# Staging the sample states ahead of their transposes, and a new order of the pool work in a token mixer

**Profiler page.** The page is one execution under the profiler, slowest core; times in us unless marked ns, Lnnn a source line. Parts: engine busy times, 40 slices in busy tenths (PEclk is TensorE's granted clock), DMA queues, the critical chain, the costliest instruction groups (busy, mean ns, idle before and its releaser), DMA issues.

```text
span 1327.8 us, 19769 instructions; the slowest of 8 cores (1321.1 to 1327.8 us)
## 1 busy us (share of the span) xinstructions
PE 1217.6 (92%) x6916; PEld 633.8 (48%) x6916; DVE 594.2 (45%) x933; ACT 324.2 (24%) x713; POOL 155.3 (12%) x277
## 2 busy tenths in 40 slices
PE   3799999999999999777999877999999999999993
PEld 1345445445454444555766643444454454444441
DVE  2354344343443546544555432453443443444476
ACT  3432111111111115543443424421111111111132
POOL 2200000000000001421232230100000000000023
PEclk9899999999999999979999987999999999999997
DMA  9940702405005070600000067006006031040033
GB/s 175 241 79 17 95 0 28 69 1 66 7 1 72 1 96 1 96 3 17 1 1 1 2 93 116 0 17 96 1 5 92 1 48 24 1 72 1 1 128 143
DMA packets 45041, 63.37 MB, mean 48 GB/s; under 512 B 4191, under 2 KB 32863, under 8 KB 44944
## 3 DMA queue, kind: packets, MB, share of 16 engines
q0 software_dynamic: 36528, 41.03, 22.2%
q1 hardware_dynamic: 8416, 21.08, 4.7%
HBM read 93.63 MB, written 9.50 MB: 78 GB/s over the span
## 4 chain that ended last, share of the span: by engine, by line
PE 82%; DMA 6%; ACT 4%; issue 4%; DVE 3%; POOL 1%; ACTq 0%; DVEq 0%; SPq 0%; POOLq 0%
PE ps L437 47%; PE ps L467 23%; PE ps L509 5%; DMA ring<-ffn_up 3%; PE ps L687 2%; PE ps L531 2%; ACT hT L376 2%; DMA xres<-xp 1%; PE ps L372 1%; DMA ring<-w_in 1%; ACT hp L342 1%; DVE tbuf L643 1%; DVE xres L474 0%; POOL scr L571 0%; DMA yp<-scr 0%
## 5 line engine op out<-in xcount | busy, mean ns | idle before, releaser
L437 PE MATMUL ps<-hT,ring 128*128 128x512 bf16 (+1 forms) x3520 | 693.4, 351 | 21.3 <-ACT hT L376 9.0
L437 PEld LDWEIGHTS ps<-hT,ring 128*128 128x128 bf16 x3520 | 321.2, 99 | 372.9 <-issue 40.7
L445 DVE TENSOR_TENSOR scr<-scr,ps 128x512 bf16<-128x512 f32 (+1 forms) x220 | 133.6, 607 | 530.1 <-PE ps L437 466.7
L467 PE MATMUL ps<-ring,scr 128*128 128x512 bf16 x1496 | 359.5, 380 | 7.8 <-DVE xres L474 7.8
L443 ACT ACTIVATE scr<-ps 128x512 f32<-128x512 f32 (+1 forms) x220 | 117.0, 532 | 782.0 <-PE ps L437 775.3
L474 DVE SCALAR_TENSOR_TENSOR xres<-ps,xres 128x512 f32<-128x512 f32 x408 | 276.1, 689 | 51.4 <-PE ps L467 44.9
L467 PEld LDWEIGHTS ps<-ring,scr 128*128 128x128 bf16 x1496 | 143.6, 98 | 171.8 <-issue 13.5
L509 PE MATMUL ps<-hT,ring 128*128 128x256 bf16 (+1 forms) x864 | 98.6, 275 | 8.3 <-ACT scr L632 8.3
L509 PEld LDWEIGHTS ps<-hT,ring 128*128 128x128 bf16 x864 | 82.9, 101 | 21.6 <-issue 10.1
L342 ACT ACTIVATE hp<-xres 128x1024 bf16<-128x1024 f32 x68 | 71.0, 1047 | 23.1 <-DMA xres<-xp 15.8
L253 POOL DMA_DIRECT2D ring<-ffn_gate x12 | 11.1, 928 | 500.6 <-PE ps L437 491.4
(11 more groups left out here) (76 smaller groups left out, 344.8 us busy)
## 6 DMA issues: line engine op xcount, KB each, us to landing
xres<-xp SPq DMA_DIRECT2D x16, 512.0 KB, 11.3
ring<-ffn_gate POOLq DMA_DIRECT2D x8, 1024.0 KB, 13.8
ring<-ffn_up POOLq DMA_DIRECT2D x8, 1024.0 KB, 19.2
ring<-ffn_down POOLq DMA_DIRECT2D x8, 1024.0 KB, 16.5
ring<-w_in POOLq DMA_DIRECT2D x4, 1024.0 KB, 13.8
yp<-ost SPq DMA_DIRECT2D x8, 512.0 KB, 2.7
yp<-scr SPq DMA_DIRECT2D x8, 512.0 KB, 2.7
ring<-ffn_gate POOLq DMA_DIRECT2D x4, 768.0 KB, 11.4
```

Source lines behind the costliest of these rows:

```text
L437: ins = e.matmul(ps[bank][:, 0:N], lhsT=ring_gu(slot)[:, kc, jj * 128:(jj + 1) * 128], rhs=hT[:, kc, tok0:tok0 + N], start=(kc == 0), stop ...
L445: P.op("dve", lambda e: e.tensor_tensor(out=aT[:, buf, jj, 0:N], in0=sg[:, sk, 0:N], in1=ps[ub][:, 0:N], op=ALU.mult), reads=[("sg", sk), ...
L467: ins = e.matmul(ps[db][:, 0:512], lhsT=aT[:, buf, jj, ti * 128:(ti + 1) * 128], rhs=ring_dn(ds)[:, jj, dh * 512:(dh + 1) * 512], start=(j ...
```

**Starting point.**

| | before |
|---|---|
| lowest time of the runs | 1330.47 us |
| profiled execution, its own time | 1329.39 us |
| profiled execution, span of the slowest core | 1327.8 us |
| PE busy | 1217.6 us (92%) |
| DVE busy | 594.2 us (45%) |
| ACT busy | 324.2 us (24%) |
| POOL busy | 155.3 us (12%) |

**Reference program.**

```python
def layer_step(x, conv_hist, pool_hist, p0, ...):
    x = x + 0.5 * swiglu(rmsnorm(x, norm_ffn1), ffn1_gate, ffn1_up, ffn1_down)
    h = rmsnorm(x, norm_mix)
    proj = h @ w_in                      # D_MODEL 1024 -> gb, gc, u, p of 512 each
    ...
    conv_out, new_conv = short_conv(gc * u, conv_hist, conv_w)      # 3 taps
    y_conv = gb * conv_out
    y_pool, new_pool = multi_scale_pool(p, pool_hist, p0, pool_w, pool_scale)  # means over 2/4/8/16
    x = x + jnp.concatenate([y_conv, y_pool], axis=-1) @ w_out
    x = x + 0.5 * swiglu(rmsnorm(x, norm_ffn2), ffn2_gate, ffn2_up, ffn2_down)
    return rmsnorm(x, norm_final), new_conv, new_pool
```

**Modification.** The sample states' staging copies (ScalarE) are taken out of the functions that transpose them, get a buffer each for the pool states (in buffers of the mixer that are free by then), and are put at the head of the work that is interleaved into the first item of the second feed-forward. In the mixer, `mix_pool_mm(g - 1)` moves to the head of group g (from g = 2), `mix_pool_win(0)` moves behind the third column of group 0, `mix_pool_fin(0)` and `mix_pool_mm(0)` move into group 1 ahead of `mix_pool_win(1)`, and `prompt_state_out` moves from the end of group 7 to the second column of group 8.

```diff
--- before.py
+++ after.py
@@ -744,15 +744,25 @@
         out_dmas.append(P.op("sp", lambda e: e.dma_start(out=npp[:, :], in_=sp_in[0:15, 0, :]),
                              reads=[("sp_in",)], dma=True))
 
+    def stq_buf(h, gi):
+        if h == 0:
+            return vext[:, gi // 2, (gi % 2) * 128:(gi % 2) * 128 + 120]
+        base = Bsb2 if gi < 2 else tbuf2
+        return base[:, (gi % 2) * 128:(gi % 2) * 128 + 120]
+    STQ_IDS = [("stq", h, gi) for h in range(2) for gi in range(4)]
+
     def sample_state_out_seq():
-        seq = []
-
-        def conv_part():
+        stage, fin_ = [], []
+
+        def conv_stage():
             for i in range(4):
                 ve = vexts[:, i, :].rearrange("p (s e) -> p s e", s=SSEQ)
                 P.op("act", lambda e, ve=ve, i=i: e.activation(
                     out=stgc[:, i, :].rearrange("p (s e) -> p s e", s=SSEQ), in_=ve[:, :, 8:10], func=AF.Copy),
                     reads=[("vexts", i)], writes=[("stgc", i)])
+
+        def conv_fin():
+            for i in range(4):
                 P.op("pe", lambda e, i=i: e.transpose(out=ps[7][0:32, i * 128:(i + 1) * 128], in_=stgc[:, i, :],
                                                       identity=idf[:, :]),
                      reads=[("stgc", i), ("idf",)], writes=[("ps", 7)])
@@ -760,19 +770,23 @@
                  reads=[("ps", 7)], writes=[("sp_in",)])
             out_dmas.append(P.op("sp", lambda e: e.dma_start(out=ncs[:, :], in_=sp_in[0:32, 0, :]),
                                  reads=[("sp_in",)], dma=True))
-        seq.append(conv_part)
+        stage.append(conv_stage)
+        fin_.append(conv_fin)
         for h in range(2):
-            def pool_part(h=h):
+            def pool_stage(h=h):
+                for gi in range(4):
+                    pe_ = pexts[:, gi, :].rearrange("p (s e) -> p s e", s=SSEQ)
+                    P.op("act", lambda e, pe_=pe_, gi=gi: e.activation(
+                        out=stq_buf(h, gi).rearrange("p (s e) -> p s e", s=8),
+                        in_=pe_[:, h * 8:(h + 1) * 8, 8:23], func=AF.Copy),
+                        reads=[("pexts", gi)], writes=[("stq", h, gi)])
+
+            def pool_fin(h=h):
                 bank = 7 if h == 0 else 6
                 for gi in range(4):
-                    pe_ = pexts[:, gi, :].rearrange("p (s e) -> p s e", s=SSEQ)
-                    P.op("act", lambda e, pe_=pe_: e.activation(
-                        out=stgp[:, 0:120].rearrange("p (s e) -> p s e", s=8),
-                        in_=pe_[:, h * 8:(h + 1) * 8, 8:23], func=AF.Copy),
-                        reads=[("pexts", gi)], writes=[("stgp",)])
                     P.op("pe", lambda e, gi=gi: e.transpose(
-                        out=ps[bank][0:120, gi * 128:(gi + 1) * 128], in_=stgp[:, 0:120], identity=idf[:, :]),
-                        reads=[("stgp",), ("idf",)], writes=[("ps", bank)])
+                        out=ps[bank][0:120, gi * 128:(gi + 1) * 128], in_=stq_buf(h, gi), identity=idf[:, :]),
+                        reads=[("stq", h, gi), ("idf",)], writes=[("ps", bank)])
                 P.op("act", lambda e: e.activation(out=sp_in[0:120, h, :], in_=ps[bank][0:120, 0:512],
                                                    func=AF.Copy),
                      reads=[("ps", bank)], writes=[("sp_in",)])
@@ -780,8 +794,9 @@
                     out_dmas.append(P.op("sp", lambda e: e.dma_start(out=nps.rearrange("(h r) c -> r h c", r=120),
                                                                      in_=sp_in[:, :, :]),
                                          reads=[("sp_in",)], dma=True))
-            seq.append(pool_part)
-        return seq
+            stage.append(pool_stage)
+            fin_.append(pool_fin)
+        return stage, fin_
 
     fin_cnt = [0]
 
@@ -893,26 +908,31 @@
         if g == 2:
             assert not late_norm
             mixer_phase2_setup()
+        if g >= 2:
+            mix_pool_mm(g - 1)
         for i in range(4):
             mix_conv(g, i)
             if g < 2:
                 for _ in range(late_per_slot):
                     if late_norm:
                         late_norm.pop(0)()
-            if i == 0:
+            if g == 0:
+                if i == 2:
+                    mix_pool_win(0)
+            elif i == 0:
+                if g == 1:
+                    mix_pool_fin(0)
+                    mix_pool_mm(0)
                 mix_pool_win(g)
-                if g > 0:
-                    mix_pool_mm(g - 1)
                 if g == 8:
                     load_ffn_block(2, 0, parts="g", slots=ffn2_slots(0))
-            if i == 1:
-                if g > 0:
-                    mix_wout(g - 1)
+            if i == 1 and g > 0:
+                mix_wout(g - 1)
                 mix_pool_fin(g)
             for c in trickle.get((g, i), []):
                 c()
-        if g == 7:
-            prompt_state_out()
+            if g == 8 and i == 1:
+                prompt_state_out()
         if g == 8:
             load_ffn_block(2, 0, parts="ud", slots=ffn2_slots(0))
             load_ffn_block(2, 1, parts="g", slots=ffn2_slots(1))
@@ -921,6 +941,7 @@
     P.alias(FFN_SCR_IDS + [("ost", 1)], MIX_SCR_IDS)
     P.alias([("ost", 0)], [("F", gi_) for gi_ in range(4)])
     P.alias([("hp", 3)], [("sc_in",)])
+    P.alias(STQ_IDS, [("vext", 0), ("vext", 1), ("Bsb2",), ("tbuf2",)])
     nhp[0] = 4
     tb_banks[0] = [7, 6]
     load_ffn_block(2, 1, parts="ud", slots=ffn2_slots(1))
@@ -938,7 +959,8 @@
     pre2 = {}
     for g in range(1, len(FG)):
         pre2[(0, g - 1)] = norm_seq(FG[g][2])
-    pre2[(0, 0)] = merge(pre2[(0, 0)], sample_state_out_seq())
+    so_stage, so_fin = sample_state_out_seq()
+    pre2[(0, 0)] = so_stage + merge(pre2[(0, 0)], so_fin)
     run_ffn(2, pre2, ffn2_post, ffn2_block_start, post_now=True)
 
     fin = P.op("sp", lambda e: None)
```

**Outcome.** Faster: a run takes 1.4% less time than it did.

The changed kernel takes 1310.16 us (median) against 1329.84 us before. The ratio is 0.9858, with a 95% interval of 0.9844 to 0.9872, so the change is worth 18.9 us (17.0 to 20.7). The medians in this document count every execution, also those in which the cores of one die ran at a lower clock, while the ratios, and the gains worked out from them, use the undisturbed executions alone. The profiled execution after took 1308.79 us, with a span of 1307.3 us on core 2; the span before was 1327.8 us on core 0.

The account below looks back on a forecast made before the run. TensorE was taken to bound the kernel (92% busy). The terms 8 + 4.3 + 1.8 + 4.6 + 2 gave 20.7 us, taken as 18: 1330 to 1312 us, range 1301 to 1328.

Parts of the forecast that it names:

- The load of ffn_up: Ahead of the second feed-forward: starts when the last convolution column frees its slot, so earlier gains move it forward; no size.
- general deduction of 2.7 us: Whole kernel: 20.7 us taken as 18, as some idle time comes back as waits for ScalarE or VectorE.
- The first two groups: Mixer, groups 0 and 1: moving group 0's pool sums and finish removes 8 of 11.1 us of longest waits (L632, L376).
- The pool matmul: Mixer from group 2: run ahead of the projection sharing its banks, it no longer waits for pext copies; 4.3 of 5.0 us.
- The prompt state's transposes: Mixer: moved behind group 8's second column, worth 1.8 us.
- The staging: Second feed-forward's first item: separate buffers, copies during ffn_up's load; transposes lose 4.6 us of waits, 2 us of slow clock back.
- The place of the copies: Second feed-forward: the eight staging copies run on ScalarE during the load of ffn_up; no size of its own.
- The rival: Group 1's pool matmul: moved finish stalls TensorE some 20 us with the clock's fall; about 1334 us; slower by over 2%: 0.03.
- the other terms: Forecast gains outside the mixer's first two groups: 4.3, 1.8, 4.6 and 2 us.

**Why the prediction was right.**

The gain forecast was 18 us and the gain measured is 18.9 us, 1310.16 against 1312 us. The bound was read rightly: TensorE stayed 92% busy in both kernels, and nearly all of the gain is TensorE idle time and slow clock taken out of the mixer and of the second feed-forward's first item. Put in alone, the mixer's new order is worth 10.2 us (ratio 0.9923) and the staging of the sample states 6.9 us (0.9948); that is the whole of it within the intervals. The load of ffn_up did move forward with what was gained ahead of it, from 778.51 to 767.45 us.

That the total came out within a microsecond is partly luck. The terms added up to 20.7 us, and the two parts timed alone to 17.1. The term of the mixer's first two groups was about 4 us too large and its mechanism was wrong in part; a general deduction of 2.7 us, which no row gave, took most of that back.

**The first two groups: 8 us forecast, 3.9 measured, and a mechanism that fell.** The prediction held that moving group 0's pool additions on GpSimd, and their finish on VectorE, would shorten two waits of TensorE: one of 5.2 us for a ScalarE copy of a convolution column (L632), and one of 5.9 us for the ScalarE copy of a transposed norm tile (L376).

The first did go, to 1.1 us, and the finish was behind it. But VectorE had not stood there waiting for GpSimd, as the prediction said. The rows before (start us, us):

```profile
560.71 0.72 POOL L566 TENSOR_TENSOR ost<-scr 128x256 f32<-128x256 f32 x1
...
563.47 0.42 DVE L586 SCALAR_TENSOR_TENSOR scr<-ost,pext 128x256 bf16<-128x256 f32 x1
...
564.28 0.21 DVE L594 TENSOR_TENSOR scr<-ost,pext 128x15 bf16<-128x15 f32 x1
...
564.58 0.22 ACT L599 ACTIVATE pext<-pext 128x16 f32<-128x16 f32 x1 [0.68 <-DVE vhalo L622]
...
565.08 0.38 ACT L632 ACTIVATE scr<-ps 128x256 f32<-128x256 f32 x1 [0.20 <-issue]
```

GpSimd's last addition (L566) ended at 561.43 us, and VectorE came to the mean that needs it (L586) only at 563.47. The twelve instructions of the finish themselves kept VectorE busy from 560.00 to 564.49 us without a wait, and ScalarE's queue stood at four small copies (L599), one behind each window's finish, with the copy L632 behind them.

The second wait was put down to the norm statistics standing behind GpSimd's additions. The statistics did come earlier, as the last power (L350) on GpSimd shows, before and after (start us, us):

```profile
564.60 0.55 POOL L350 TENSOR_TENSOR stt<-stt,nhalf 128x1 f32<-128x1 f32 x1
```

```profile
555.58 0.71 POOL L350 TENSOR_TENSOR stt<-stt,nhalf 128x1 f32<-128x1 f32 x1
```

They were 9 us earlier, and still the wait grew to 7.9 us. What holds it is seen on VectorE and ScalarE after the change:

```profile
566.00 4.79 DVE L355 SCALAR_TENSOR_TENSOR hp<-xres,stt,gbc 128x1024 bf16<-128x1024 f32 x3
570.72 0.41 DVE L634 TENSOR_TENSOR vext<-scr,ps 128x256 f32<-128x256 f32 x1
```

```profile
571.22 0.51 ACT L639 ACTIVATE scr<-vext,cw 128x256 f32<-128x256 f32 x1 [6.18 <-DVE vext L634]
571.64 0.19 ACT L651 ACTIVATE vhalo<-vext 128x2 f32<-128x2 f32 x1
571.73 1.00 ACT L376 ACTIVATE hT<-ps 128x1024 bf16<-128x1024 bf16 x1
```

Three norm multiplies (L355) stand in VectorE's queue ahead of the column's product L634; ScalarE's queue stands 6.18 us at L639, which needs that product; and the copy L376 that TensorE waits for is behind L639. Before, the same three stood there and took 3.67 us, so the rows before already showed what held this wait. Putting two of the three behind the column cut the wait to 4.7 us and left the time where it was (1309.71 us), since 3.2 us turned up as waits of the pool matmul for VectorE. Putting the two groups back in the old order, with the rest of the change kept, cost 3.9 us (ratio 0.9887 against 0.9858, about 1 to 7 us).

The trace shows why this is less than 8 us: the two halves of these groups went opposite ways. The halves, before and after (us; busy times of PE, PEld, DVE, ACT and POOL, with counts; PEclk, the granted clock of TensorE; DMA share; GB/s):

```profile
546.63:572.70 26.07, 19.64 (x153) 15.95 (x152) 12.78 (x38) 12.07 (x38) 10.39 (x19) 0.87 0.62 96
572.70:591.44 18.74, 10.81 (x94) 8.94 (x92) 6.45 (x10) 7.32 (x17) 4.53 (x8) 0.82 0.02 4
```

```profile
545.55:564.39 18.84, 16.91 (x153) 14.71 (x152) 8.70 (x25) 11.00 (x34) 6.34 (x13) 1.00 0.84 125
564.39:587.00 22.61, 12.02 (x95) 9.15 (x94) 11.05 (x23) 8.02 (x22) 10.01 (x12) 0.70 0.02 4
```

The first half gained 7.2 us: 4.5 of idle time (1.2 of it a wait for the load of w_in, ahead of the pool projection that moved), and 2.7 because the same number of matmuls ran at a granted clock of 1.00 instead of 0.87. The second half, from the transposes that wait for L376 on, lost 3.9 us again: 2.7 of idle time (the longer wait, and the pool matmul with its own waits) and 1.2 of busy time, with the granted clock at 0.70 instead of 0.82. The prediction counted no clock in these groups, either way.

**The pool matmul: 4.3 us forecast.** This mechanism held. From group 2 on the pool matmul runs ahead of the projection that shares its PSUM banks, a column of matmuls lies between the two, and with this edit alone the waits for the projection's copies fell from 5.0 to 0.7 us. Groups 2 to 7 gained 4.5 us in the trace of the whole change; the edit alone is timed at 3.1 us (1.3 to 4.8). The order has a price where the column between is short: in the sample tokens' group, with 128 columns to a matmul instead of 256, the projection now waits 0.8 us for the copies of the pool matmul's result.

**The prompt state's transposes: 1.8 us forecast, 2.6 in the trace** (4.5 to 1.9 us). The wait of 1.8 us is gone, and the other one fell from 1.2 to 0.9 us. This move was not run alone.

**The staging: 4.6 us of waits and 2 us of clock forecast, 9.4 in the trace, 6.9 (4.8 to 9.2) timed alone.** Before, one buffer carried all eight copies of the pool states, so that copy, transpose and next copy followed one another through two engines. The first two transposes before:

```profile
801.94 0.29 PE L773 MATMUL ps<-idf,stgp 128*120 128x128 f32 x1 [1.22 <-ACT stgp L769]
802.78 0.30 PE L773 MATMUL ps<-idf,stgp 128*120 128x128 f32 x1 [0.55 <-ACT stgp L769]
```

The first three came about 0.84 us apart. The prediction took the waits alone, but the 0.3 us that each transpose ran by itself also lay on the path; in a row four of them start within 0.44 us. And the slow clock was under-counted on this core: the two batches of sixteen matmuls behind the transposes took 6.22 and 5.23 us, with a granted clock of 0.58 and 0.68 as means between the levels of 1.2 and 2.4 GHz, and take 3.62 us each after, at 1.00. That is 4.2 us; 0.5 us came back in the batch ahead of them, and about 1 us as waits for the norm's copies. The timed gain is smaller than this core's trace. That fits the clock having cost less on four of the eight cores before (see the last section), but how the cores make up the slowest core's time is not shown. The granted clock before, in the stretch of the first four transposes and in those of the two batches (us; busy times of PE, PEld, DVE, ACT and POOL, with counts; PEclk; DMA share; GB/s):

```profile
800.73:804.90 4.17, 1.26 (x4) 0.64 (x5) 0.69 (x1) 1.99 (x7) 1.12 (x3) 0.81 1.15 175
804.90:811.10 6.20, 6.20 (x18) 2.30 (x16) 0.00 (x0) 1.39 (x3) 0.00 (x0) 0.58 1.13 156
...
813.72:818.79 5.07, 5.07 (x17) 2.00 (x16) 2.98 (x3) 1.19 (x2) 0.00 (x0) 0.68 0.87 201
```

**The place of the copies: no part of the gain.** The prediction named the load of ffn_up as the time in which the copies run. With the separate buffers kept and the copies put back right ahead of their transposes, the kernel took 1309.89 us (0.9859 against 0.9858 for the whole change): four copies of about 0.22 us run in a row ahead of the transposes, and only one wait of 0.85 us is left.

**The rival**, a stall of some 20 us at group 1's pool matmul, did not come: the pool matmul there waited 0.84 us and the projection behind it 0.56 us. The piece from group 0's output projection to the start of group 2 did grow from 19.0 to 19.5 us. The rival's 1334 us shows no working: 20 us of stall against the other terms' 12.7 us would be about 1337 us.

**What to carry to other kernels.**

Where two engines hand one small buffer to and fro, every step waits for the other engine and pauses the matmuls around it: here a copy and its transpose took 0.84 us, against 0.11 us for a transpose in a row of four. Separate buffers removed that even with the copies left where they were. Move a matmul that shares PSUM banks with a projection to where a stretch of other matmuls lies between them. Before a wait is put down to a slow producer, follow the queues of the engines between: the wait for a ScalarE copy here was three VectorE multiplies, two queues away, and a wait that is shortened alone comes back if the same queue is needed again soon after. Count the slow clock behind a long wait with the wait: it was worth 2.7 us beside 4.5 us of idle time here.

**What the runs showed of the hardware that was not expected.**

VectorE and GpSimd slowed each other when the moved additions met the norm multiplies. Over the span before, a norm multiply (L355) took 1.273 to 1.285 us; after, three of them in a row took 4.79 us, up to 1.653 us each, while two of GpSimd's additions, 0.63 us each as a rule, took 3.00 us (the slowest 1.429) between 566.7 and 569.7 us:

```profile
566.72 3.00 POOL L571 TENSOR_TENSOR scr<-scr 128x269 f32<-128x269 f32 x2
569.86 1.52 POOL L566 TENSOR_TENSOR ost<-scr 128x256 f32<-128x256 f32 x1
```

The multiplies without additions beside them kept their time: 1.278 to 1.280 us each with the two groups in the old order, and 2.47 us for the two that ran after the additions when they were put behind the column, while the one still beside them took 1.65 us. The slowing is 1.1 of the 2.0 us by which the wait for L376 grew; the rest is that VectorE came to the multiplies 1.0 us after TensorE had begun to wait, against 0.1 us in the kernel before. The Trainium skill, page "SBUF — State Buffer", section "Who interferes with whom", states that a VectorE instruction with two SBUF inputs contends with a GpSimd instruction that reads SBUF; L355 reads xres and gbc, and the trace agrees, with both engines slower.

The slow clock did not hit all cores alike. In the kernel before, on four of the eight cores the two batches behind the transposes took 6.2 to 6.4 and 5.2 to 5.3 us; on the other four 4.8 to 5.3 and 3.62 us. After, all eight cores show 3.62 us for both. So the clock's part of the staging's gain is about 4.2 us on some cores and 1.1 to 1.7 us on others, and one core's trace does not give its size. The Trainium skill, page "TensorE: Matmul & The Clock Gate", Part 1, states that the default state is the throttled one and that activity releases it; the rows agree, in that the granted clock of core 0 before was 1.00 ahead of a stretch of 4.17 us in which TensorE was busy for 1.26 us, 0.81 in it and 0.58 behind it.

The load of ffn_up after the last column, which all gains ahead of it must pass, took 12.64 to 16.16 us in the profiles of these kernels, with the same bytes.
